# The turn of probabilities moved to the head of each softmax pipeline step

### What is the reference?

```python
s = jnp.einsum('bhqd,bhkd->bhqk', qi, k).astype(jnp.float32) * scale
s = jnp.where(kpos[None, :] <= qpos[:, None], s, NEG)
p = jax.nn.softmax(s, axis=-1).astype(v.dtype)
o = jnp.einsum('bhqk,bhkd->bhqd', p, v)
```

### What was edited?

In `pipeline`, the step `turn` of head n - 3 is appended ahead of `scores` of head n, and no longer behind the values of the pairs. Every engine follows the list, so PE's transposes come ahead of its scores and values, and ACT's copy of them ahead of the exponentials. Nothing else is edited.

```diff
         for n in range(count + LAG + 2):
+            if 0 <= n - LAG < count:
+                step("turn", first + n - LAG)
             if n < count:
                 step("scores", first + n)
...
-            if 0 <= n - LAG < count:
-                step("turn", first + n - LAG)
             m = n - LAG - 1
             if per_unit == 1 and 0 <= m < count:
                 step("values", first + m)
```

### What does the profiler show before the change?

How to read it: one execution, slowest core, us unless ns; L and a number is a source line. 1 busy time by engine, 2 the same in 40 slices (tenths; PEclk the granted TensorE clock), 3 DMA queues, 4 the chain that set the end, 5 groups by cost and what they waited for, 6 DMA issues and landing times.

```text
span 774.8 us, 12891 instructions
## 1 busy us (share of the span) xinstructions
PE 761.5 (98%) x4980; PEld 669.5 (86%) x4980; DVE 518.7 (67%) x828; ACT 409.7 (53%) x616; POOL 99.7 (13%) x74
## 2 busy tenths in 40 slices
PE   9999999999999999999999999999999999999997
PEld 8998877799978887999786799799777999999996
DVE  5985556666665658577966976898857755555554
ACT  5544445453665453446676557575745544444443
POOL 3341000000100004111300208701000000000002
PEclk9999999999999999999999999999999999999999
DMA  9965643344664555576833374674327575656541
GB/s 332 336 211 175 214 164 108 119 154 124 197 233 159 180 163 163 188 210 192 256 135 109 113 237 150 213 225 157 110 61 232 184 242 183 208 176 210 174 152 55
DMA packets 77660, 139.54 MB, mean 180 GB/s; under 512 B 7185, under 2 KB 15649, under 8 KB 77601
## 3 DMA queue, kind: packets, MB, share of 16 engines
q1 hardware_dynamic: 75744, 132.15, 52.4%
q0 software_dynamic: 1856, 6.57, 2.5%
HBM read 134.90 MB, written 1.06 MB: 175 GB/s over the span
## 4 chain that ended last, share of the span: by engine, by line
PE 84%; DVE 7%; issue 3%; ACT 2%; POOL 2%; DMA 1%; SPq 1%; POOLq 0%; ACTq 0%; DVEq 0%
PE acc L1092 12%; PE acc L1094 12%; PE acc L1093 12%; PE acc L1100 12%; PE acc L1102 12%; PE acc L1101 12%; DVE w_lo L819 2%; PE acc L1407 1%; DMA raw<-in_w_in_even 1%; PE acc L1441 1%; DVE acc L2311 1%; PE acc L1275 1%; PE acc L1380 1%; PE acc L1320 1%; PE acc L1391 1%
## 5 line engine op out<-in xcount | busy, mean ns | idle before, releaser
L819 DVE TENSOR_TENSOR w_lo<-raw,w_hi 128x1024 fp32r<-128x1024 f32 (+1 forms) x224 | 274.8, 1243 | 168.0 <-ACT w_hi L799 90.2
L1100 PE MATMUL acc<-x_hi,w_hi 128*128 128x256 f32 x840 | 234.8, 280 | 0.6 <-DVE x_lo L2286 0.4
L1102 PE MATMUL acc<-x_hi,w_lo 128*128 128x256 f32 x840 | 232.2, 276 | 0.0
L1101 PE MATMUL acc<-x_lo,w_hi 128*128 128x256 f32 x840 | 232.1, 276 | 0.0
L799 ACT ACTIVATE w_hi<-raw 128x1024 fp32r<-128x1024 f32 (+1 forms) x128 | 133.6, 1045 | 125.8 <-PE acc L1102 63.8
L789 ACT ACTIVATE w_hi<-raw 128x1024 fp32r<-128x1024 f32 x109 | 116.1, 1065 | 104.3 <-PE acc L1102 54.8
L1100 PEld LDWEIGHTS acc<-x_hi,w_hi 128*128 128x128 f32 x840 | 157.7, 188 | 3.5 <-issue 2.7
L1101 PEld LDWEIGHTS acc<-x_lo,w_hi 128*128 128x128 f32 x840 | 157.8, 188 | 0.8 <-issue 0.5
L1102 PEld LDWEIGHTS acc<-x_hi,w_lo 128*128 128x128 f32 x840 | 157.7, 188 | 0.0
L1092 PE MATMUL acc<-w_hi,cat_hi 128*128 128x512 f32 x272 | 108.9, 400 | 0.2 <-DVE w_lo L819 0.2
L1094 PE MATMUL acc<-w_hi,cat_lo 128*128 128x512 f32 x272 | 106.2, 390 | 0.0
(11 more groups left out here) (303 smaller groups left out, 898.7 us busy)
## 6 DMA issues: line engine op xcount, KB each, us to landing
raw<-in_w_ff SPq DMA_DIRECT2D x32, 1024.0 KB, 5.3
raw<-in_w_in_even SPq DMA_DIRECT2D x28, 1024.0 KB, 5.0
raw<-in_w_in_odd SPq DMA_DIRECT2D x16, 1024.0 KB, 5.4
raw<-in_w_in SPq DMA_DIRECT2D x16, 1024.0 KB, 5.5
raw<-in_w_out_even SPq DMA_DIRECT2D x12, 1024.0 KB, 5.7
raw<-in_w_out SPq DMA_DIRECT2D x4, 1024.0 KB, 4.9
raw<-in_w_in_even SPq DMA_DIRECT2D x4, 512.0 KB, 6.3
raw<-in_w_ukv_even SPq DMA_DIRECT2D x8, 256.0 KB, 3.3
```

The costliest lines, as they stand in the source:

```text
L819: ins = eng.tensor_tensor(lo, r, hi.bitcast(F32), ALU.subtract)
L1100: pe.matmul(o, wh[k][:, fs], hi[:, ka, :], start=start and f % 2 == 0, stop=False, skip_group_check=True)
L1101: pe.matmul(o, wh[k][:, fs], lo[:, ka, :], start=False, stop=False, skip_group_check=True)
L1102: ins = pe.matmul(o, wl[k][:, fs], hi[:, ka, :], start=False, stop=stop, skip_group_check=True)
```

### How long did it take before?

| what | value |
|---|---|
| time, median of 3 runs | 777.46 us (777.3 to 778.45) |
| the profiled execution's own time | 776.73 us |
| span in the profile | 774.8 us |
| PE busy | 761.5 us (98%) |
| DVE busy | 518.7 us (67%) |
| ACT busy | 409.7 us (53%) |
| 375 to 410 us (MoBA pipeline, 35 us) | PE 35.00, DVE 26.19, ACT 23.54 us busy |
| `w_lo` subtractions on DVE (L819) | 224, 1243 ns each |
| copies to `turned` on ACT (L1715) | 32, median 472 ns |

### Did it help?

The kernel now needs 1.3% more time.

| what | before | after |
|---|---|---|
| time, median of 5 runs | 777.3 us (776.69 to 778.45) | 787.87 us (786.02 to 788.97) |
| span in the profile | 774.8 us | 787.1 us |
| PE busy | 761.5 us | 766.0 us |
| mean granted clock of TensorE | 0.999 | 0.994 |

The ratio is 1.0129, with a 95% interval of 1.0118 to 1.0139: about 10 us slower (10.6 by the medians). The forecast was 779.8 us. The profiled execution after was the slowest of the five, 788.97 us. In the profile most of it arises in MoBA's pipeline: PE's first MoBA scores start at 345.56 us before and 346.28 after, and the first transposes behind that pipeline (L1221) at 433.8 and 445.0, so 10.5 us are lost between the two; the first scores of the band pipeline stand at 547.44 and 558.57, no further behind.

What follows compares the result with a forecast made beforehand. The prediction took PE, 98% busy, to bound the pipelines. It summed 777.5 + 1.8 (MoBA) + 1.0 (band) - 0.5 (gain from the move) = 779.8 us, with a range of 776.8 to 786.

Steps and rivals of the forecast that it cites:

- The lost hold joins ACT and DVE into one chain that PE must wait for: From step 3 of each pipeline, high copy, subtraction, reductions and exponentials form one chain: 8.4 us a pair, PE 8.0.
- The move itself gives back half a microsecond (a whole one at most): Moved transposes and copies: PE waits only 0.8 us before the transposes, so a gain of perhaps 0.5 us.
- MLA absorbs it and the band pipeline loses 1 us: Band pipeline: two pairs, shorter on PE, lose 1 us together; MLA's steps hold whole pieces and should absorb the chain.
- MoBA's six pairs of steps fall behind by 0.4 us each, less 0.6: 1.8 us: MoBA's half-piece steps: the chain falls 0.4 us behind in each of six pairs, 2.4, less 0.6 starting slack: 1.8 us.

### Why the direction was right and the size wrong

The main cause of the measured slowdown is that VectorE lost its hold. A list of held weight pieces is built from neighbours in the list of steps (a piece right ahead of `scores`); the moved `turn` came between, so from step 3 of every pipeline on DVE subtracts `w_lo` ahead of reducing the scores, and PE waits for what comes of them. With the hold put back and the move kept, the kernel took 776.54 us; with the hold taken away from the kernel before and no move, 791.53 us; the changed kernel took 787.87 and the kernel before 777.3.

Point by point:

- *The lost hold joins ACT and DVE into one chain that PE must wait for.* Right, and shown by those two runs: the hold is worth 11.1 us (ratios 1.0129 and 0.9986). One part was missed. The prediction had PE wait at the scores, for the last maximum, and read from the kernel before that almost nobody on PE waits for the copies. In the changed kernel's trace PE waits 3.9 us at the scores, but also 2.1 us at the transposes, for ACT's copy to `turned` (0.8 us before): the same chain delays that copy too.
- *The move itself gives back half a microsecond (a whole one at most).* About right: 1.1 us with the hold in place (ratio 0.9986, interval 0.9976 to 0.9995). PE's wait of 0.8 us for the copy ahead of its transposes is gone in that kernel. With the hold lost the move gives back 3.5 us (787.87 us against 791.53, by the ratios 1.0129 and 1.0174), which the prediction didn't count. In the old order the copy stands behind the late exponentials. There PE's transposes wait 4.6 us for it and 4.0 us for the normalised probabilities; in the new order the two are 2.1 us and nothing.
- *MLA absorbs it and the band pipeline loses 1 us.* About right: with the hold put back in MoBA alone, ratio 1.0005 against 0.9986 with it everywhere, so the two lose 1.5 us together. In the trace of the changed kernel 1.2 us are lost from the first band scores on, 0.8 of them at one wait.
- *MoBA's six pairs of steps fall behind by 0.4 us each, less 0.6: 1.8 us.* This is the step that failed. MoBA cost 9.6 us (1.0129 against 1.0005). The chain was sized on one pair of steps in the middle of the pipeline, and that pair was taken for all six. Such regular steps cost even less than that: with the hold put back in steps 3 to 7 only, the rest of MoBA cost 2.3 us, and in that trace PE waits for a maximum there once, 0.36 us, while 1.73 us lie at the pipeline's end. There PE stands before a piece for the low part of the attention output (`cat_lo`), which on DVE comes behind the product of an activation gate (L2021). The trace of the changed kernel has the same wait:

```profile
418.84 1.22 DVE L2021 SCALAR_TENSOR_TENSOR R<-R,acc 128x1024 f32<-128x1024 f32 x1 [2.03 <-ACT R L1640]
419.97 0.42 DVE L2198 TENSOR_TENSOR cat_lo<-gated,cat_hi 128x256 fp32r<-128x256 f32 x1
420.49 0.47 PE L1092 MATMUL acc<-w_hi,cat_hi 128*128 128x512 f32 x1 [1.78 <-issue]
```

Steps 3 to 7 cost 7.3 us, and the forecast gave them less than 1.

In the profiled execution the waits of PE that come of steps 3 to 7 are 5.72 us in place of 0.79. Three things that the middle pair doesn't show stand behind them and the lost time. The lines of the second, from the changed kernel:

```profile
379.46 2.40 POOL L2491 TENSOR_TENSOR R<-R,trig 128x1024 f32<-128x1024 f32 x1 [15.10 <-ACT R L1654]
380.37 2.58 DVE L819 TENSOR_TENSOR w_lo<-raw,w_hi 128x1024 fp32r<-128x1024 f32 x1 [1.11 <-ACT w_hi L789]
```


1. *Rotations.* In two of these steps DVE also runs two products of a rotation, 1.22 and 1.23 us. Before, the reductions followed them directly; now `w_lo` comes between, and rotation, `w_lo` and reductions last from 385.22 to 389.46 us while PE waits. With these products cut to a quarter in both steps, 3.2 us less work on DVE, those waits fell from 5.72 to 2.68 us: 3.0 us of that work had not been hidden. The time fell by 3.2 us.
2. *POOL beside DVE.* A `w_lo` that starts at 380.37 us, while POOL has a product from 379.46 to 381.86, takes 2.58 us in place of 1.22. This is the Trainium skill's rule, "SBUF — State Buffer", section "Who interferes with whom": a VectorE instruction with two SBUF inputs contends with a GpSimd instruction that reads SBUF, and the one that comes second is blocked until the first is done. The trace agrees: the subtraction ends at 382.95, 1.1 us after POOL's. A slow `w_lo` costs nothing when it stands behind the reductions: in the kernel with the hold put back it took 2.17 us, and that kernel was the fastest. How much of the 7.3 us it makes was not isolated by a run; an estimate from the trace is at most 2.58 - 1.22 = 1.4 us of waiting, by which it delays the chain.
3. *The clock.* From 385.3 to 389.6 us PE stood 1.03 and 2.79 us, with 0.52 us of work between, and from 389 to about 396 us its granted clock was 0.50 to 0.52, the 1.2 GHz level, where the kernel before had 1.00 throughout. By the windows that is 3.1 us more of PE time in the profiled execution, the slowest of five. It is not the main cause: an execution whose mean granted clock was 0.998, against 0.994 in the profiled one, still took 786.8 us. A run that put the hold back for the two heads around this place gained 3.4 us, not the 5 to 8 that was expected of it; in its trace an earlier pair of waits (1.07 and 0.83 us) had a low stretch of its own behind it, 1.7 us of lost work.

### What carries over to other kernels?

Where a schedule is read off the neighbourhood of steps in a shared list, moving one step changes engines that do nothing in it: compare every engine's order of instructions, not only those that the edit names. When a moved instruction makes a chain, size it at the steps with the most other work, and not at the average ones: here two steps with a rotation, one of them beside POOL's product, and the end of the pipeline held most of the loss. And where a stall of some microseconds on PE is possible, allow for what the clock can take afterwards; in the profiled execution that was 3.1 us behind 3.8 us of waits, in others less.

### What did the runs show of the hardware that was not expected?

The granted clock isn't a function of the last wait alone. In the changed kernel waits of 1.07 and 0.83 us around 376 us left the clock at 1.00, while in the kernel with the hold put back for two heads the same two waits (PE busy 1.93 of 3 us, then 2.17 of 3) were followed by 0.83 and 0.60 over the stretches of 3 us. With the rotations shortened, waits of 0.99 and 1.19 us were followed by 0.75, 0.50 and 0.89. That a comparable stall costs nothing in one kernel and 1.7 us (3 x 0.17 + 3 x 0.40) in the next is part of why differences between these runs don't add up exactly. The Trainium skill, "TensorE: Matmul & The Clock Gate", Part 1, says that the gate's observation runs free of the kernel's own timing; that the same stall had both outcomes agrees with it, but no run here isolates the reason.
